# A prefetch hint for the back edge of the turn loops of three mixture-of-experts stages

### Which function is being tuned?

```python
def hier_moe(x, w_group, b_group, w_expert, b_expert, w_gate, w_up, w_down):
    t = x.reshape(B * S, D)
    g_prob = jax.nn.softmax((t @ w_group + b_group).astype(jnp.float32), axis=-1)
    g_val, g_idx = lax.top_k(g_prob, 1)
    ...
    e_val, e_idx = lax.top_k(e_prob, EXPERT_TOP_K)
    e_val = e_val / jnp.sum(e_val, axis=-1, keepdims=True)
    weights = g_val * e_val
    ...
    hid = jax.nn.silu(jnp.einsum('td,edf->tef', t, w_gate)) * jnp.einsum('td,edf->tef', t, w_up)
    hid = hid * combine.astype(hid.dtype)[:, :, None]
    out = jnp.einsum('tef,efd->td', hid, w_down)
```

### What was edited?

```diff
@@ -3300,7 +3300,7 @@
         peeled = 2 if self.ahead else 0
         for turn in range(peeled):
             self.tensor_pairs(pe, first, turn, None if turn else first_more)
-        with pe.Fori(peeled, self.turns) as turn:
+        with self.turn_loop(pe, peeled) as turn:
             self.tensor_pairs(pe, first, turn, None)
         for b in range(4, 8):
             T.uses[b] += self.turns * self.pairs * self.in_tile[f"ready{b}"]
@@ -3329,6 +3329,10 @@
         net.unit += SLOTS * self.turns
         for j, (sem, v, per) in enumerate(release):
             net.released[first + SLOTS * (self.turns - 1) + j] = (sem, v + per * (self.turns - 1))
+
+    def turn_loop(self, eng, first):
+
+        return self.net.nc.Fori(first, self.turns, engines=[eng.engine], hint_back_edge=True)
 
     def tensor_pairs(self, pe, first, turn, more):
 
@@ -3567,7 +3571,7 @@
             if q == 0:
                 for i in range(NT):
                     self.prior.finish(dve, i)
-        with dve.Fori(apart, self.turns) as turn:
+        with self.turn_loop(dve, apart) as turn:
             for q in range(self.pairs):
                 self.vector_pair(dve, turn, q)
         for i in range(NT):
@@ -3628,7 +3632,7 @@
         for what in ("slots_copied", "weigh_ready"):
             pool.sem_inc(self.s(what), 1)
             pool.sem_inc(self.s("over_" + what), 1)
-        with pool.Fori(0, self.turns) as turn:
+        with self.turn_loop(pool, 0) as turn:
             for q in range(self.pairs):
                 at = [[self.load_slot(pool, turn, q, e, i) for i in range(NT)] for e in range(2)]
                 more = self.load_more(pool, turn, q)
@@ -3731,7 +3735,7 @@
             self.scalar_pair(act, 0, q)
         if apart:
             self.load_rows(act, (self.prior.s("finished"), self.prior.base("finished") + 1))
-        with act.Fori(apart, self.turns) as turn:
+        with self.turn_loop(act, apart) as turn:
             for q in range(self.pairs):
                 self.scalar_pair(act, turn, q)
 
```

### What did one profiled run look like?

How to read it: one execution, slowest core, us unless ns; L and a number is a source line. 1 busy time by engine, 2 the same in 40 slices (tenths; PEclk the granted TensorE clock), 3 DMA queues, 4 the chain that set the end, 5 groups by cost and what they waited for, 6 DMA issues and landing times.

```text
span 1820.0 us, 25589 instructions
## 1 busy us (share of the span) xinstructions
PE 1647.6 (91%) x8424; PEld 914.2 (50%) x8425; DVE 815.8 (45%) x1458; ACT 372.4 (20%) x703; POOL 184.1 (10%) x508
## 2 busy tenths in 40 slices
PE   7998897999979979999989999999979988888886
PEld 6644553767644549656765495454443322222221
DVE  7843301787541054866676877556750000000002
ACT  2342210323231120132342210121141100101010
POOL 0210221000012220000000000000011111101010
PEclk9989999899999989999999999999999999999999
DMA  9106599675439972533413244433489999999996
GB/s 377 49 1 277 213 421 422 240 277 210 165 124 381 422 325 93 200 134 141 197 46 138 116 186 179 161 122 128 185 326 421 422 422 422 422 422 422 422 422 261
DMA packets 70763, 469.22 MB, mean 258 GB/s; under 512 B 7880, under 2 KB 12656, under 8 KB 15360
## 3 DMA queue, kind: packets, MB, share of 16 engines
q1 hardware_dynamic: 66304, 457.56, 61.6%
q10 hardware_dynamic: 4352, 10.35, 1.6%
HBM read 466.82 MB, written 1.06 MB: 257 GB/s over the span
## 4 chain that ended last, share of the span: by engine, by line
PE 63%; DMA 19%; DVE 12%; issue 3%; ACT 2%; SPq 0%; DVEq 0%; PEld 0%; POOL 0%; PEldq 0%; ACTq 0%; POOLq 0%
DMA ring_sb<-stream 19%; PE bank L412 15%; PE bank L3416 11%; PE bank L306 7%; PE bank L407 5%; PE bank L3451 4%; DVE ring_sb L506 3%; PE bank L3473 2%; PE bank L293 2%; PE bank L339 2%; PE bank L1288 2%; PE bank L2466 1%; PE bank L3351 1%; PE bank L1278 1%; PE bank L1724 1%
## 5 line engine op out<-in xcount | busy, mean ns | idle before, releaser
L3416 PE MATMUL bank<-ring_sb,scratch_sb 128*64 128x256 f32 (+1 forms) x2048 | 346.9, 490 | 75.3 <-DMA ring_sb<-stream 63.1
L3416 PEld LDWEIGHTS bank<-ring_sb,scratch_sb 128*64 128x64 f32 x2048 | 150.0, 137 | 275.1 <-issue 193.3
L506 DVE TENSOR_TENSOR ring_sb<-ring_sb 128x2048 f32<-128x2048 f32 x76 | 176.4, 2321 | 99.0 <-PE bank L412 49.2
L3606 DVE TENSOR_TENSOR scratch_sb<-scratch_sb,bank 128x256 f32<-128x256 f32 (+1 forms) x32 | 17.7, 555 | 383.5 <-PE bank L3416 383.5
L3451 PE MATMUL bank<-ring_sb,scratch_sb 128*64 128x512 f32 x736 | 165.1, 597 | 0.0
L412 PE MATMUL bank<-ring_sb,scratch_sb 128*128 128x512 f32 x280 | 126.0, 608 | 9.0 <-DVEq L507 5.5
L412 PE MATMUL bank<-ring_sb 128*128 128x512 f32 x288 | 127.1, 592 | 1.3 <-DVEq L507 1.3
L306 PE MATMUL bank<-xT_sb,ring_sb 128*128 128x256 f32 x576 | 125.7, 380 | 0.0
L306 PEld LDWEIGHTS bank<-xT_sb,ring_sb 128*128 128x128 f32 x576 | 109.0, 190 | 15.6 <-issue 0.9
L3661 POOL COPY scratch_sb<-scratch_sb 128x128 f32 x256 | 62.7, 296 | 512.1 <-PE bank L3416 436.3
L412 PE MATMUL bank<-ring_sb,xT_sb 128*128 128x512 f32 x216 | 96.8, 593 | 1.6 <-ACTq L112 0.8
(11 more groups left out here) (445 smaller groups left out, 1981.5 us busy)
## 6 DMA issues: line engine op xcount, KB each, us to landing
ring_sb<-stream SPq DMA_DIRECT2D x428, 1024.0 KB, 15.4
rows_sb<-rows ACTq DMA_DIRECT2D x12, 512.0 KB, 7.5
scratch_sb<-stream SPq DMA_DIRECT2D x3, 1024.0 KB, 10.2
xT_sb<-xT SPq DMA_DIRECT2D x2, 512.0 KB, 7.2
x_sb<-x SPq DMA_DIRECT2D x1, 1024.0 KB, 20.2
scratch_sb<-bias_by_distance ACTq DMA_DIRECT2D x1, 1024.0 KB, 5.2
xT_sb<-stream SPq DMA_DIRECT2D x1, 1024.0 KB, 13.6
out<-x_sb ACTq DMA_DIRECT2D x2, 512.0 KB, 2.6
```

What stands on the lines that cost most here:

```text
L506: steps(eng.tensor_tensor(net.slot(o), net.slot(a), net.slot(b), op))
L3416: mm = pe.matmul(T.bank[b][e * TILE:(e + 1) * TILE, 0:self.F], self.xs[e][:, kk, :], ws[e][:, k, cols], start=kk == 0, stop=kk == KT - 1, ...
```

### How long did it take before?

| | |
|---|---|
| median of 3 runs | 1826.17 us (1824.64 to 1829.24) |
| span of the profiled execution | 1820.0 us |
| TensorE matmul busy | 1647.6 us (91%) |
| VectorE, ScalarE, GpSimd busy | 815.8, 372.4, 184.1 us |
| chain that ended last | TensorE 63%, DMA 19%, VectorE 12%, issue 3% |

### Faster or slower?

Change in run time: +0.82%.

With the hints the kernel takes 1837.26 us (median of 4 runs, 1835.09 to 1845.01) against 1826.31 us before (4 runs, the three of the table before and one more): 10.95 us more, a ratio of 1.0082 with a 95% interval of 1.0059 to 1.0105. The profiled execution took 1838.75 us and has a span of 1837.0 us. The time lies inside the forecast range, on the side that was given a chance of 0.25 (slower by over 0.3%).

A forecast was written before the change was run, and what follows sets the result against it. TensorE was taken to bound the first two expert stages and the weight stream the third. About 0 us saved, with hint instructions hidden, left 1826.5 us predicted, 8 times in 10 between 1820 and 1838 us.

The forecast's parts named there:

- a cheaper back edge saves TensorE nothing: First two stages' turn loops: TensorE's back edge is already hidden behind queued matmuls; the next turn starts without idle time.
- the third stage swallows what happens on the engines: Third stage's loop: TensorE's wait for the weight stream, about 4.2 us per looped turn, swallows anything on the engines' side.
- So the sum is about 0 us saved, and a few hint instructions per turn, hidden where the back edge is: All three turn loops: about 0 us saved; the few added hint instructions per turn are hidden like the back edge.
- The way in which the time would end slower: First two stages: hints' fetches push out needed code; eight turns pay about 2.5 us each, giving 1846 us; slower 0.25.
- code moved by some slots changes waits by a few us either way: Code behind the first hint moves, so waits such as 1.29 and 3.64 us can change by that much either way.
- GpSimd's late turn in the first stage is off the path: GpSimd's copies start late after 11.20 us, but end at 251.19 us, before TensorE's product starts at 252.69 us without waiting.
- the forecast that nothing would change: Whole kernel: time stays within 0.3% of before, given a chance of 0.65.

### Why the prediction missed the direction

The main cause: a prefetch hint for the closing branch, given at the top of every turn of TensorE's loops, keeps the block of instructions behind the loop from being fetched early, and TensorE waits for it behind the loop, 5.5 us behind the first expert stage and 4.8 us behind the second. With TensorE's hint alone the kernel took 1838.52 us, with the other three engines' hints alone 1823.0 us, with a do-nothing instruction in its place 1824.33 us, and with the hint at the turn's end 1826.53 us, beside 1825.66 us before. The change itself took 1837.26 us.

- **That a cheaper back edge saves TensorE nothing** held: before the change no back edge of TensorE in the first two stages had idle time ahead of it but for the stream's waits, and none has after.
- **That the third stage swallows what happens on the engines** held for its loop: 58.4 us of waits for the stream before and 58.5 us after, in 45 waits each. The reading left out a wait of 3.78 us, put down to issue, ahead of that stage's first product; with the change TensorE waits 1.25 us there, for GpSimd.
- **"So the sum is about 0 us saved, and a few hint instructions per turn, hidden where the back edge is"** is the step that failed. It priced the hint as an instruction and the branch as taken. The branch falls through once per loop, and the hint had a second effect at that place: one exposed fetch behind each of the first two loops, 5.54 + 4.84 = 10.4 us. The stretch behind the second loop grew by 4.2 us beyond its wait (9.0 us in all); TensorE is busy there for 19.97 instead of 14.21 us, at a mean granted clock of 0.68 instead of 0.77.
- **The way in which the time would end slower** named instruction fetches as the cost, and put them in the wrong place: one of 2.5 us in each of eight turns, 20 us, by code pushed out. In these stages no turn paid one beside the two waits at the second pair of the first turn, which were there before. The first two loops paid one each behind their end, about 5 us apiece; behind the third no new wait stands.
- **That code moved by some slots changes waits by a few us either way** was right for the waits themselves: with the do-nothing instruction the two waits at the second pair of the first turn took 2.5 and 4.4 us instead of 1.29 and 3.64 us. That kernel's time did not show it, at 0.9988 of before (0.9975 to 1.0001).
- **That GpSimd's late turn in the first stage is off the path** was only partly tested. Its waits put down to issue, 11.2 and 1.5 us before from the 226th to the 310th us, are gone in the change and with the other engines' hints alone, and with them 13 of 14 fetches of 8 KB. TensorE's 4.7 us of waits for the stream went too. The kernel gained at most 0.3% by it (0.9970 to 1.0002), and the runs do not settle whether that is a gain at all.

In sum, the two stretches behind the loops grew by 14.3 us and the first stage's pairs took 3.7 us less, which makes 10.6 us. The medians lie 10.95 us apart, the two traces 17.0 us; of the traces' other 6.4 us, 6.0 stand ahead of the first stage's products and between the first and second stage's, where the kernels of the runs that were no slower are longer as well. The forecast range held the time by 0.7 us, and by luck, as the fetch that made it slower was not among its terms; the forecast that nothing would change did not hold.

### What carries over to other kernels?

Before a hint is put on a loop's closing branch, look in the trace for fetches of instructions in the turns after the first. Where there are none, as with the 16 KB packets here, the hint has nothing to bring in, and the exit can lose the block that would have been fetched ahead. Give the hint engine by engine, to those whose turns do fetch (here the fetches went, and a gain in time was not parted from none), and read the first straight code behind the loop for a new wait put down to issue.

### What did the runs show of the hardware?

- A hint on TensorE's closing branch, given at the top of the turn, goes with the loss of one early fetch, that of the block behind the loop: the last 16 KB packet of the first turn is there before (218 to 220 and 550 to 552 us), with the other engines' hints alone, with the do-nothing instruction and with the hint late, and missing in both kernels with TensorE's hint at the top. It does not stop every fetch: another 16 KB packet comes in the first turn in both cases (210 to 212 us before, 214 to 216 us after). The Trainium skill, Runtime: NRT & Kernel Launch, section Instruction fetch mechanics, calls the prefetch purely sequential; the kernels without that hint agree, as far as a packet ahead of its use can show it, and the measurement decides for the others. No packet shows in its place, and what the fetch did instead was not measured.
- An instruction block that was not fetched early cost TensorE 3.9 to 5.5 us at these exits, and the mean clock granted from the loop's end to the next long run of products was lower in the change (0.63 instead of 0.71, and 0.68 instead of 0.77).
- In the first stage the repeated 8 KB fetches go with the waits of TensorE for the stream: 14 and 15 packets with 4.7 and 4.0 us before and with TensorE's hint alone, 1 packet and no such wait in the other four kernels. By which way the one makes the other was not tried.
